# Three slots for past keys and values, x loaded through GpSimd's queue, and a fixed first PSUM bank for two stages of a transformer layer

## The chip, the cores and the metric

One Trainium2 chip, all eight of its cores; each core computes one sequence of the batch and the cores exchange nothing. The metric is the time of one launch on the device in microseconds, that of the slowest core. Lower is better.

## The reference

One layer of a streaming encoder, float32 in and out, on `x` of 8 x 4096 x 1024; 16 meta tokens are put in front and dropped at the end.

```
h = layer_norm(concat(meta, x))
z = h @ w_in                       # 1024 -> 512 + 384 + 256 + 32 + 2048
y_pool = (trailing means over 2/4/8/16 tokens - token) @ pool_w * pool_scale @ p_pool
q = rms_norm(c_q) @ w_uq           # 8 heads, 64 + 32 (rope)
k, v = rms_norm(c_kv) @ w_uk, w_uv # 8 heads, 64 each; the rope key is shared
y_mla = softmax(q k / sqrt(96), causal by chunks of 64) v @ p_mla
t = (g0 * y_pool + g1 * y_mla) @ w_out          # g: sigmoid gates
h = layer_norm(ALPHA * h + t)
a = h @ w_ffn_up                   # 1024 -> 2 * 2816
c = causal depthwise conv of width 3 over a
f = (silu(c_gate) * c_up) @ w_ffn_down
out = layer_norm(ALPHA * h + f)[16:]
```

## The kernel before

A core walks through its sequence in chunks of 512 tokens (`T`), numbered 0 to 7; the meta tokens are chunk -1. After a head that computes chunks -1 and 0, eight periods follow. Period i does the feed-forward part of chunk i, and between its matmuls the attention of chunk i+1.

The parts of a period on TensorE, in the order in which they are issued:

- `front1(i+1)`: transposes of the next chunk's normalized x, and the projections to the latents and the pooling branch.
- `transposes` of chunk i (line L324).
- `period(i)`: 22 x 2 **up** groups of 8 matmuls each (L507), each into one PSUM bank that VectorE empties with the convolution (L988 and L991). After the fourth of them stand the 16 groups of `front2(i+1)`. Then **down** (L523): `half` 0 and 1, each 22 steps over the hidden channels x 4 row blocks, which add up in four banks (4 to 7) until the half is complete; VectorE then empties them (L1023). Between the down matmuls stand the scores (L422) and values (L440) of chunk i+1's attention.
- `merge(i+1)`: four single matmuls of the pooling map, gates and branch projections (L312), and the output projection (L480).

`stage_order` writes out this order by hand. It numbers the dense matmuls n = 0 to 527 (0 to 351 up, 352 to 439 first half of down, 440 to 527 second half), gives each n a weight, and hands out the attention's tokens in proportion to the weight, from n = 356 to 519. Tokens for VectorE stand at fixed n: `xstat`, `xnorm` and `xcast` of row block s of chunk i+2 at 366, 374 and 396 plus 34 s, so `xstat` 2 stands at n = 434, just ahead of the four steps that empty the first half's banks (436 to 439). All engines walk through the same list, and each executes its own share of it in order.

Attention works in items of 128 keys: one score matmul into bank 2 or 3, an exponential on ScalarE (L669), a value matmul into bank 0 or 1. A head has one item of meta keys, 4 per past chunk and 4 of its own chunk: chunk 7 has 8 x 33. When a head is complete, VectorE takes the reciprocal (L924, 3.4 us) and scales (L927). Past keys and values come from device memory in units of two chunks (8 items) into `NK` = 2 slots `kslots`; the sync queue walks through the releases of all slots in TensorE's order, and loads the next unit into the slot that came free: keys (L1233), then values (L1235), on one semaphore per slot. TensorE waits for both before a unit's first score.

PSUM banks are handed out by `Banks`: `take` goes round from `lo` to `hi`, and waits for whoever empties the bank; `span` sets the limits and keeps the place in the round. It is called with (0, 8) when a period starts, (4, 8) at the first down matmul, and (2, 8) ahead of merge.

x arrives in two buffers `xr` (row blocks 0 and 2 in one, 1 and 3 in the other). `load_x` (L590) stands in ScalarE's list: blocks 2 and 3 of chunk i+2 at the tokens `xstat` 2 and 3, blocks 0 and 1 of chunk i+3 after the last token of period i. A load waits until the buffer's former block is cast and stored. GpSimd computes the inverse deviations (L1106, L1109), stores the normalized x as residual (L1117), loads it back (L1127) and stores the output (L1132). Each chunk uses 58 weight units of 512 KB or less, which the sync queue loads into six slots.

Of the kernel before, what the change touches and what calls it, by code (L numbers as in the profile page):

```python
# [13 lines left out]
T = 512  # L14
# [7 lines left out]
NK = 2  # L22
# [52 lines left out]
class Banks:  # L75
# [9 lines left out]

    def take(self, *keys):
        i = self.i
        if i < self.lo or i >= self.hi:
            i = self.lo
        self.i = i + 1 if i + 1 < self.hi else self.lo  # L90
        return i, self.swap(i, *keys)
# [38 lines left out]
def stage_order(i, NT):  # L130


    dense = [("up", jc, br, kc) for jc in range(NFC) for br in range(2) for kc in range(8)]
    dense += [("down", 0, kc, s) for kc in range(NFC) for s in range(4)]
    if i < NT - 1:
        dense += [("down", 1, kc, s) for kc in range(NFC) for s in range(4)]
    else:
        dense += [("down", 1, kc, s) for s in range(4) for kc in range(NFC)]
    more = i + 1 < NT
    attn = list(attn_order(i + 1)) if more else []  # L140
    first, last = 356, len(dense) - 8
    weight = [1.0 if first <= n < last else 0.0 for n in range(len(dense))]
    total = sum(weight)
    marks = {}
    if more:
        marks[2 * 16] = [("front2",)]
        for g in range(4):
            marks[360 + 28 * g] = [("window", g)]
    if i + 2 < NT:
        for s in range(4):  # L150
            marks.setdefault(366 + 34 * s, []).append(("xstat", s))
            marks.setdefault(374 + 34 * s, []).append(("xnorm", s))
            marks.setdefault(396 + 34 * s, []).append(("xcast", s))
# [36 lines left out]
def build_once(NT, table, strict):  # L190
# [17 lines left out]
    with st:  # L208
# [11 lines left out]
        halo = [sb(f"halo{i}", [128, 2 * NFC * 2], F32) for i in range(2)]  # L220
# [34 lines left out]
        halo_v = [t[:].rearrange("p (b c t) -> p b c t", b=2, t=2) for t in halo]  # L255
# [30 lines left out]
        def tensor_program(pe):  # L286
# [6 lines left out]
            def unit(key):  # L293
                used[key[1]].append(key)
                pe.wait_ge(*S.at(("landed", key)))
# [129 lines left out]
            def value(j, k):  # L425
# [9 lines left out]
                elif kind == "past":  # L435
                    V = slot_of(ukey)[:, 1024 + blk * 128:1024 + (blk + 1) * 128]
# [50 lines left out]
            def period(i):  # L487
                down_bank, wd = {}, {}
                banks.span(0, 8)
# [68 lines left out]
            for i in range(NT):  # L558
# [8 lines left out]
                banks.span(2, 8)  # L567
# [4 lines left out]
        def scalar_program(act):  # L572
            def load_x(j, s):
# [149 lines left out]
            def period(i):  # L723
                for tok in ORDER[i]:
# [11 lines left out]
                    elif tok[0] == "xstat":  # L736
                        if tok[1] == 0:
                            load_rope(i + 2)
                        if tok[1] >= 2:
                            load_x(i + 2, tok[1])  # L740
                if i + 3 < NT:
                    load_x(i + 3, 0)
                    load_x(i + 3, 1)
# [7 lines left out]
            load_x(-1, 0)  # L751
            load_rope(-1)
            load_x(0, 1)
            act.wait_ge(*S.at(("landed", "consts")))
            act.wait_ge(*S.at(("half", 0)))
            load_x(0, 0)
            for j in (-1, 0):
                front1(j)
                if j < 0:
                    load_x(0, 2)  # L760
                    load_x(0, 3)
# [4 lines left out]
                if j == 0 and NT > 1:  # L766
                    load_x(1, 0)
                    load_x(1, 1)
                attention(j)
                if j == 0 and NT > 1:  # L770
                    load_x(1, 2)
                    load_x(1, 3)
                merge(j)
            if NT > 2:
                load_x(2, 0)
                load_x(2, 1)
# [317 lines left out]
        def gpsimd_program(pool):  # L1094
# [23 lines left out]

            def load_residual(j, s):
# [69 lines left out]
            mixer_norm(0)  # L1189
            for i in range(NT):  # L1190
# [9 lines left out]
                if i + 2 < NT:  # L1200
                    for s in range(4):
                        input_norm(i + 2, s)
                for s in range(4):
                    output_norm(i, s)
                    if s > 0 and i + 1 < NT:
# [8 lines left out]
        def sync_program(sp):  # L1214
# [11 lines left out]
            def load_past(key):  # L1226
# [3 lines left out]
                if hi == j * T:  # L1230
# [3 lines left out]
                    *S.dma(f"past_in{sl}", ("landedk", key)))  # L1234
# [121 lines left out]
```

## Time and profile before

| | |
|---|---|
| three runs without the profiler | 3011.2, 3140.6, 3153.3 us (median 3140.6) |
| profiled execution, own time | 2999.3 us |
| its span on the slowest core (5) | 2997.8 us; the others 2952.1 to 2997.8 |
| granted TensorE clock, mean | 0.919 to 0.929 of full speed |
| matmuls | 11008 |

The profiled execution is shown everywhere below. The granted clock has two levels in the trace, 1.0 (2.4 GHz) and 0.5 (1.2 GHz). Busy shares of TensorE include the overlap of pipelined matmuls, so the idle time in brackets and the start times tell more than the lengths.

### The profile page before, as it was taken

Reading aid. Unit: us, or ns where it says so; the run is one execution under the profiler, and the core shown is the slowest. Engines: PE = TensorE matmul, PEld = TensorE weight load, DVE = VectorE, ACT = ScalarE, POOL = GpSimd, SP = SyncE. Lnnn points to the kernel's source line nnn. Section 1 sums busy time; section 2 is a strip of 40 time slices with the busy share of each in tenths; the row PEclk is TensorE's granted clock in tenths of the full one; section 3 lists DMA queues with packets and bytes.
Section 4 is the critical chain, followed back from the end, with each engine's and each line's share of the span. In section 5 each row is a group of like instructions: output and inputs, shape, how many; then the busy total and the mean of one; then the engine's idle time right before and its main releaser. Section 6 shows DMA issues by size and latency. Waiting matters only on the chain.

```text
span 2997.8 us, 42174 instructions; the slowest of 8 cores (2952.1 to 2997.8 us)
## 1 busy us (share of the span) xinstructions
PE 2397.5 (80%) x11008; PEld 1008.7 (34%) x11008; DVE 1794.1 (60%) x2516; ACT 1484.1 (50%) x2919; POOL 253.7 (8%) x490
## 2 busy tenths in 40 slices
PE   0055549989988997898889997888988889788795
PEld 0021214434433443334333442334423344233342
DVE  2226417887786777557854786446844478321785
ACT  0024205552666266625576367744577545677151
POOL 2111101201000100010000100000000010000100
PEclk9996779999989998999899998899989999799898
DMA  9999883455434543454345553454534445233442
GB/s 158 148 227 175 138 156 110 145 164 182 156 108 143 188 154 108 125 199 138 106 132 139 187 165 94 118 154 148 169 96 118 128 166 169 64 90 88 169 141 78
DMA packets 131825, 422.71 MB, mean 141 GB/s; under 512 B 16000, under 2 KB 23424, under 8 KB 130736
## 3 DMA queue, kind: packets, MB, share of 16 engines
q1 hardware_dynamic: 103904, 303.87, 33.9%
q0 software_dynamic: 20320, 94.94, 14.9%
q10 hardware_dynamic: 7376, 21.19, 2.4%
q8 instruction: 105, 1.72, 0.2%
q14 instruction: 120, 0.98, 0.1%
HBM read 401.43 MB, written 77.92 MB: 160 GB/s over the span
## 4 chain that ended last, share of the span: by engine, by line
PE 45%; DVE 19%; DMA 15%; issue 11%; ACT 6%; another core or an unknown queue 2%; POOL 1%; DVEq 1%; SPq 0%; ACTq 0%; POOLq 0%
PE ps L312 17%; DVE sb_cc L988 7%; PE ps L523 7%; PE ps L422 7%; PE ps L440 6%; DMA sb_kslot<-kvv 5%; DMA sb_wslot<-wtb 5%; DVE sb_cc L991 4%; PE ps L480 3%; ACT sb_pt L669 3%; PE ps L507 3%; DMA sb_xr<-x 2%; DMA res<-sb_xr 2%; DVE sb_rec L924 2%
## 5 line engine op out<-in xcount | busy, mean ns | idle before, releaser
L669 ACT ACTIVATE sb_pt<-ps 128x512 bf16<-128x512 f32 (+5 forms) x1224 | 678.0, 561 | 247.4 <-PE ps L422 196.1
L507 PE MATMUL ps<-sb_hTh,sb_wslot 128*128 128x512 bf16 x2816 | 618.0, 381 | 1.6 <-DVE sb_hTh L980 1.2
L523 PE MATMUL ps<-sb_wslot,sb_arena 128*128 128x512 bf16 x1408 | 519.3, 401 | 118.9 <-DVE sb_cc L991 89.6
L312 PE MATMUL ps<-sb_hTx,sb_wslot 128*128 128x512 bf16 (+2 forms) x1872 | 416.8, 372 | 116.9 <-DMA sb_wslot<-wtb 73.4
L924 DVE RECIPROCAL sb_rec<-ps 64x512 f32<-64x512 f32 (+1 forms) x72 | 217.0, 3014 | 406.4 <-PE ps L440 404.4
L422 PE MATMUL ps<-sb_qa,sb_kslot 96*128 96x512 bf16 x896 | 361.5, 404 | 67.9 <-DMA sb_kslot<-kvv 45.3
L507 PEld LDWEIGHTS ps<-sb_hTh,sb_wslot 128*128 128x128 bf16 x2816 | 274.5, 98 | 336.3 <-issue 16.0
L440 PE MATMUL ps<-sb_pt,sb_kslot 128*128 128x512 bf16 x896 | 355.1, 396 | 0.0
L714 ACT ACTIVATE sb_cc<-ps,sb_consts 128x512 f32<-128x512 f32 x352 | 273.3, 776 | 142.0 <-DVE sb_arena L1005 102.1
L312 PEld LDWEIGHTS ps<-sb_hTx,sb_wslot 128*128 128x128 bf16 (+1 forms) x1872 | 174.0, 102 | 336.6 <-issue 163.2
L991 DVE SCALAR_TENSOR_TENSOR sb_cc<-ps,sb_consts,sb_cc 128x510 f32<-128x510 f32 x352 | 263.4, 748 | 38.4 <-DVE sb_cc L988 2.3
L988 DVE SCALAR_TENSOR_TENSOR sb_cc<-ps,sb_consts,sb_cc 128x511 f32<-128x511 f32 x352 | 262.8, 747 | 36.6 <-ACT sb_cc L714 35.7
L691 ACT ACTIVATE sb_cc<-ps,sb_consts 128x512 f32<-128x512 f32 (+1 forms) x144 | 92.4, 644 | 316.8 <-PE ps L312 302.3
L523 PEld LDWEIGHTS ps<-sb_wslot,sb_arena 128*128 128x128 bf16 x1408 | 140.1, 100 | 256.7 <-issue 176.1
L720 ACT ACTIVATE sb_cc<-sb_cc 128x512 f32<-128x512 f32 x176 | 111.1, 631 | 182.5 <-DVE sb_cc L997 182.4
L422 PEld LDWEIGHTS ps<-sb_qa,sb_kslot 96*128 96x128 bf16 x896 | 89.6, 100 | 298.8 <-issue 279.6
L312 PE MATMUL ps<-sb_cn,sb_wslot 128*128 128x512 bf16 (+1 forms) x288 | 70.9, 384 | 138.1 <-DMA sb_wslot<-wtb 70.6
L1106 POOL TENSOR_SCALAR sb_stat<-sb_stat 128x1 f32<-128x1 f32 (+1 forms) x98 | 58.7, 599 | 1386.2 <-DVE sb_stat L793 1384.2
L480 PE MATMUL ps<-sb_wslot,sb_arena 128*128 128x512 bf16 (+1 forms) x528 | 120.0, 386 | 22.4 <-DMA sb_wslot<-wtb 20.8
L1005 DVE TENSOR_TENSOR sb_arena<-sb_cc 128x512 bf16<-128x512 f32 x176 | 120.2, 683 | 11.9 <-ACT sb_cc L720 11.9
L790 DVE BATCH_NORM_STATS2 sb_stat<-sb_xr 128x6 f32<-128x512 f32 (+1 forms) x33 | 22.8, 692 | 173.0 <-DMA sb_xr<-x 172.4
L440 PEld LDWEIGHTS ps<-sb_pt,sb_kslot 128*128 128x128 bf16 x896 | 90.4, 101 | 83.8 <-issue 20.7
(103 smaller groups left out, 2323.0 us busy)
## 6 DMA issues: line engine op xcount, KB each, us to landing
sb_wslot<-wtb SPq DMA_DIRECT2D x454, 512.0 KB, 4.1
wtb<-wts POOLq DMA_DIRECT2D x54, 512.0 KB, 29.8
sb_kslot<-kvv SPq DMA_DIRECT2D x96, 256.0 KB, 4.9
sb_kslot<-kvk SPq DMA_DIRECT2D x96, 192.0 KB, 3.6
sb_xr<-x ACTq DMA_DIRECT2D x32, 512.0 KB, 6.9
res<-sb_xr POOLq DMA_DIRECT2D x32, 512.0 KB, 5.6
sb_htm<-res POOLq DMA_DIRECT2D x32, 512.0 KB, 7.3
out<-sb_htm POOLq DMA_DIRECT2D x32, 512.0 KB, 4.5
```

The source lines that it names most:

```text
L312: ins = pe.matmul(ps[b][0:lhsT(i).shape[1], 0:Tt], lhsT=lhsT(i), rhs=rhs(i), start=i == 0, stop=i == n - 1)
L422: pe.matmul(ps[b][0:M, n0:Tt], lhsT=K, rhs=qa[0:96, h * T + n0:h * T + Tt], start=True, stop=True).then_inc(*S.up("pe_scored", ("s", j, k)))
L440: pe.matmul(ps[o][:, n0:Tt], lhsT=V, rhs=pt[k % NP][0:M, n0:Tt], start=first, stop=last).then_inc(*S.up("pe_valued", ("pv", j, k)))
L480: ins = pe.matmul(ps[b][0:R, :], lhsT=arena[:, (8 + kc) * T + s * 128:(8 + kc) * T + s * 128 + R], rhs=wo[kc // 4][:, (kc % 4) * 512:(kc % ...
L507: ins = pe.matmul(ps[b][:, :], lhsT=wu[:, kc * 256 + br * 128:kc * 256 + (br + 1) * 128], rhs=hTh[:, kc * T:(kc + 1) * T], start=kc == 0, ...
L523: ins = pe.matmul(ps[b][:, :], lhsT=arena[:, kc * T + s * 128:kc * T + (s + 1) * 128], rhs=wd[kc // 4][:, (kc % 4) * 512:(kc % 4 + 1) * 51 ...
L669: act.activation(out=p[0:M, n0:Tt], in_=ps[2 + k % 2][0:M, n0:Tt], func=AF.Exp, scale=ATTN_SCALE).then_inc(*S.up("act_exped", sig))
L714: act.activation(out=c[:, 0:T], in_=p[:, :], func=AF.Identity, bias=cst(C_CB + ch), scale=cst(C_CW + 88 + ch)).then_inc(*S.up("act_conv", ...
L924: dve.reciprocal(out=rec[0:64, 0:Tt], in_=o[64:128, 0:Tt]).then_inc(*S.up("dve_attn", ("rec", j, h)))
L988: dve.scalar_tensor_tensor(out=c[:, 1:T], in0=p[:, 0:T - 1], scalar=cst(C_CW + 44 + ch), in1=c[:, 1:T], op0=ALU.mult, op1=ALU.add).then_in ...
L991: dve.scalar_tensor_tensor(out=c[:, 2:T], in0=p[:, 0:T - 2], scalar=cst(C_CW + ch), in1=c[:, 2:T], op0=ALU.mult, op1=ALU.add).then_inc(*S. ...
L1005: dve.tensor_tensor(out=arena[:, jc * T:(jc + 1) * T], in0=cv[d][:, 0:T], in1=cv[4 + d][:, 0:T], op=ALU.mult).then_inc(*S.up("dve_glu", (" ...
```

## The change

Four edits, made together.

1. `NK` is 3: a third slot for past keys and values. Its room comes from `halo0`, which becomes a part of `oT`. Keys and values of a slot have a semaphore each; the first score of a unit waits for the keys alone, its first value matmul for the values.
2. `load_x` for chunks 2 to 7 moves from ScalarE's list to GpSimd's: block 2 right behind the storing of block 1, block 3 behind that of block 2, block 0 of the next chunk behind that of block 3, block 1 of the next chunk behind the first output block. ScalarE keeps the loads of the head (`load_first_x`).
3. A new method `Banks.start` also sets the next bank: a period starts with bank 0 (the first one with bank 2), a merge with bank 2.
4. The weight of n = 440 to 443, the first four matmuls of down's second half, is 3.

What is computed stays the same.

```diff
-NK = 2
+NK = 3
+    def start(self, lo, hi, i):
+        self.lo, self.hi, self.i = lo, hi, i
-    weight = [1.0 if first <= n < last else 0.0 for n in range(len(dense))]
+    weight = [(3.0 if 440 <= n < 444 else 1.0) if first <= n < last else 0.0 for n in range(len(dense))]
...
-                pe.wait_ge(*S.at(("landed", key)))
+                pe.wait_ge(*S.at(("landedk" if key[1] == "kv" else "landed", key)))
...
+                    if blk == 0:
+                        pe.wait_ge(*S.at(("landed", ukey)))
                     V = slot_of(ukey)[:, 1024 + blk * 128:1024 + (blk + 1) * 128]
...
-                banks.span(0, 8)
+                banks.start(0, 8, 2 if i == 0 and NT > 1 else 0)
...
-                banks.span(2, 8)
+                banks.start(2, 8, 2)
...
-                        if tok[1] >= 2:
-                            load_x(i + 2, tok[1])
-                if i + 3 < NT:
-                    load_x(i + 3, 0)
-                    load_x(i + 3, 1)
...
+            def load_x(j, s):
+
+                before = (j, s - 2) if s >= 2 else (j - 1, s + 2)
+                pool.wait_ge(*S.at(("rstored",) + before))
+                pool.wait_ge(*S.at(("hb", "in") + before))
+                pool.dma_start(out=xr[s % 2][:, :], in_=x_d[j * T + s * 128:j * T + (s + 1) * 128, :]).then_inc(
+                    *S.dma(f"x_next{s % 2}", ("xin", j, s)))
...
                         input_norm(i + 2, s)
+                        if s in (1, 2):
+                            load_x(i + 2, s + 1)
+                        elif s == 3 and i + 3 < NT:
+                            load_x(i + 3, 0)
                 for s in range(4):
                     output_norm(i, s)
+                    if s == 0 and i + 3 < NT:
+                        load_x(i + 3, 1)
...
-                    *S.dma(f"past_in{sl}", ("landedk", key)))
+                    *S.dma(f"past_keys_in{sl}", ("landedk", key)))
```

How the lists move, at three places. A number behind a name is the buffer's or the bank's.

TensorE at the switch from up to down in the sixth period, before (`sb_arena` holds the hidden channels, `x8` is a group of eight):

```order
L507 MATMUL ps2<-sb_hTh,sb_wslot4 128x512 x8
L507 MATMUL ps3<-sb_hTh,sb_wslot4 128x512 x8
L507 MATMUL ps4<-sb_hTh,sb_wslot5 128x512 x8
L507 MATMUL ps5<-sb_hTh,sb_wslot5 128x512 x8
L523 MATMUL ps6<-sb_wslot0,sb_arena 128x512
L523 MATMUL ps7<-sb_wslot0,sb_arena 128x512
L523 MATMUL ps4<-sb_wslot0,sb_arena 128x512
L523 MATMUL ps5<-sb_wslot0,sb_arena 128x512
L523 MATMUL ps6<-sb_wslot0,sb_arena 128x512
L422 MATMUL ps2<-sb_qa,sb_kmeta 16x512
L422 MATMUL ps3<-sb_qa,sb_kslot0 128x512
L523 MATMUL ps7<-sb_wslot0,sb_arena 128x512
```

and with the change:

```order
L512 MATMUL ps0<-sb_hTh,sb_wslot4 128x512 x8
L512 MATMUL ps1<-sb_hTh,sb_wslot4 128x512 x8
L512 MATMUL ps2<-sb_hTh,sb_wslot5 128x512 x8
L512 MATMUL ps3<-sb_hTh,sb_wslot5 128x512 x8
L528 MATMUL ps4<-sb_wslot0,sb_arena 128x512
L528 MATMUL ps5<-sb_wslot0,sb_arena 128x512
L528 MATMUL ps6<-sb_wslot0,sb_arena 128x512
L528 MATMUL ps7<-sb_wslot0,sb_arena 128x512
L528 MATMUL ps4<-sb_wslot0,sb_arena 128x512
L425 MATMUL ps2<-sb_qa,sb_kmeta 16x512
L425 MATMUL ps3<-sb_qa,sb_kslot0 128x512
L528 MATMUL ps5<-sb_wslot0,sb_arena 128x512
```

The last four up groups, which VectorE empties last, stood in banks 2 to 5 and now stand in 0 to 3. The four down groups now take the banks of older groups, and the first two scores the banks of the two youngest.

VectorE around the end of down's first half in the fourth period, before (`sb_htm` are the row blocks to which down's banks are added, `sb_rec` and `sb_oT` end a head of the attention):

```order
L790 BN_STATS sb_stat<-sb_xr0 128x6
L791 BN_STATS sb_stat<-sb_xr0 128x6
L793 BN_AGGR sb_stat<-sb_stat 128x2
L1023 SCALAR_TENSOR_TENSOR sb_htm0<-sb_htm0,ps6 128x512
L1023 SCALAR_TENSOR_TENSOR sb_htm1<-sb_htm1,ps7 128x512
L1023 SCALAR_TENSOR_TENSOR sb_htm2<-sb_htm2,ps4 128x512
L924 RECIPROCAL sb_rec<-ps1 64x512
L927 TENSOR_TENSOR sb_oT<-ps1,sb_rec 64x512
L1023 SCALAR_TENSOR_TENSOR sb_htm3<-sb_htm3,ps5 128x512
```

and with the change:

```order
L787 BN_STATS sb_stat<-sb_xr0 128x6
L788 BN_STATS sb_stat<-sb_xr0 128x6
L790 BN_AGGR sb_stat<-sb_stat 128x2
L1020 SCALAR_TENSOR_TENSOR sb_htm0<-sb_htm0,ps4 128x512
L1020 SCALAR_TENSOR_TENSOR sb_htm1<-sb_htm1,ps5 128x512
L1020 SCALAR_TENSOR_TENSOR sb_htm2<-sb_htm2,ps6 128x512
L1020 SCALAR_TENSOR_TENSOR sb_htm3<-sb_htm3,ps7 128x512
L921 RECIPROCAL sb_rec<-ps1 64x512
L924 TENSOR_TENSOR sb_oT<-ps1,sb_rec 64x512
```

The end of a head stood between the third and the fourth bank and now stands behind all four.

GpSimd while x of a chunk is normalized, with the change (`res` is the residual in device memory; before, the same rows without the two of line L1121):

```order
L1103 TENSOR_SCALAR sb_stat<-sb_stat 128x1
L1106 TENSOR_TENSOR sb_stat<-sb_stat,sb_expo 128x1
L1114 DMA res<-sb_xr1 128x1024
L1121 DMA sb_xr0<-x 128x1024
L1103 TENSOR_SCALAR sb_stat<-sb_stat 128x1
L1106 TENSOR_TENSOR sb_stat<-sb_stat,sb_expo 128x1
L1114 DMA res<-sb_xr0 128x1024
L1121 DMA sb_xr1<-x 128x1024
L1103 TENSOR_SCALAR sb_stat<-sb_stat 128x1
L1106 TENSOR_TENSOR sb_stat<-sb_stat,sb_expo 128x1
```

Each load of x is issued right behind the storing of the block before it.

## Rows read from the trace of the kernel before

**Rows 1.** Page, part 1: busy us (share of the span) xinstructions, per engine.
```profile
PE 2397.5 (80%) x11008; PEld 1008.7 (34%) x11008; DVE 1794.1 (60%) x2516; ACT 1484.1 (50%) x2919; POOL 253.7 (8%) x490
```

**Rows 2.** Page, part 4: the chain that ended last, shares of the span by engine.
```profile
PE 45%; DVE 19%; DMA 15%; issue 11%; ACT 6%; another core or an unknown queue 2%; POOL 1%; DVEq 1%; SPq 0%; ACTq 0%; POOLq 0%
```

**Rows 3.** Waits, whole span: who <- whom: us in total, times, longest us.
```profile
DVE sb_stat L790 <- DMA sb_xr<-x: 172.4, 16, 31.1
...
PE ps L523 <- DVE sb_cc L991: 89.6, 28, 9.5
...
PE ps L422 <- DMA sb_kslot<-kvv: 45.3, 33, 3.1
...
PE ps L523 <- DVE sb_htm L1023: 28.8, 11, 6.6
...
PE ps L312 <- DVE sb_htm L1023: 25.8, 13, 3.7
```

**Rows 4.** Timeline of the sync queue, then of TensorE, 2303 to 2309 us: start, length, instruction [idle].
```profile
2303.46 0.42 SPq L1235 DMA_DIRECT2D sb_kslot<-kvv  x1
...
2308.85 0.47 PE L422 MATMUL ps<-sb_qa,sb_kslot 96*128 96x512 bf16 x1 [1.89 <-DMA sb_kslot<-kvv]
```

**Rows 5.** TensorE in ten windows: start:end length, busy (xmatmuls), granted clock, DMA; sum.
```profile
1267.90:1274.70 6.80, 6.12 (x15) 0.50 0.26 76
...
2643.50:2646.90 3.40, 3.40 (x9) 0.50 0.20 57
sum 51.00, PE 46.10; mean PE 4.61
```

**Rows 6.** All engines in one window: PE, PEld, DVE, ACT, POOL, clock, DMA.
```profile
2291.00:2306.00 15.00, 14.20 (x60) 5.04 (x60) 4.64 (x3) 13.06 (x26) 0.00 (x0) 1.00 0.42 103
```

**Rows 7.** Timelines, third period: POOL, ACT's queue, DVE, PE.
```profile
1205.78 0.63 POOL L1117 DMA_DIRECT2D res<-sb_xr  x1 [1.94 <-DVE sb_xr L809]
...
1217.93 0.34 ACTq L590 DMA_DIRECT2D sb_xr<-x  x1
...
1223.17 0.69 DVE L790 BATCH_NORM_STATS2 sb_stat<-sb_xr 128x6 f32<-128x512 f32 x1 [9.97 <-DMA sb_xr<-x]
...
1225.69 0.59 PE L523 MATMUL ps<-sb_wslot,sb_arena 128*128 128x512 bf16 x1 [4.47 <-DVE sb_htm L1023]
```

**Rows 8.** Timelines, first period: DVE, PE.
```profile
628.45 0.69 DVE L790 BATCH_NORM_STATS2 sb_stat<-sb_xr 128x6 f32<-128x512 f32 x1 [2.00 <-DMA sb_xr<-x]
...
630.89 0.59 PE L523 MATMUL ps<-sb_wslot,sb_arena 128*128 128x512 bf16 x1 [5.98 <-DVE sb_htm L1023]
```

**Rows 9.** TensorE in five windows, columns as in group 5.
```profile
916.40:926.60 10.20, 6.75 (x16) 0.50 0.04 13
...
sum 34.00, PE 24.36; mean PE 4.87
```

**Rows 10.** DMA: issues of the page's part 6; landing of line L1127's copies.
```profile
sb_xr<-x ACTq DMA_DIRECT2D x32, 512.0 KB, 6.9
...
DMA to landing us min/median/max: 4.2/7.2/10.5
```

**Rows 11.** Timelines, sixth period, switch from up to down: PE, ACT.
```profile
2180.36 1.01 PE L523 MATMUL ps<-sb_wslot,sb_arena 128*128 128x512 bf16 x2 [1.53 <-DVE sb_cc L991]
...
2183.37 1.07 ACT L669 ACTIVATE sb_pt<-ps 16x512 bf16<-16x512 f32 x2
```

**Rows 12.** Timelines, last period, the same switch: DVE, PE.
```profile
2931.61 0.75 DVE L991 SCALAR_TENSOR_TENSOR sb_cc<-ps,sb_consts,sb_cc 128x510 f32<-128x510 f32 x1
...
2934.60 0.58 PE L523 MATMUL ps<-sb_wslot,sb_arena 128*128 128x512 bf16 x1 [8.19 <-DVE sb_cc L991]
...
2940.49 4.84 PE L523 MATMUL ps<-sb_wslot,sb_arena 128*128 128x512 bf16 x14 [1.52 <-DVE sb_cc L991]
```

**Rows 13.** Timelines, end of the sixth period: DVE, PE.
```profile
2365.07 2.48 DVE L1023 SCALAR_TENSOR_TENSOR sb_htm<-sb_htm,ps 128x512 f32<-128x512 f32 x4
...
2365.90 0.38 PE L312 MATMUL ps<-sb_pmin,sb_poolw 128*128 128x512 bf16 x1 [3.68 <-DVE sb_htm L1023]
```

More of the change, by code:

```diff
@@ L219, in build_once @@
         vmeta = sb("vmeta", [128, 1024], BF16)
-        halo = [sb(f"halo{i}", [128, 2 * NFC * 2], F32) for i in range(2)]
+        halo1 = sb("halo1", [128, 2 * NFC * 2], F32)
         hadd = sb("hadd", [128, 2 * NFC * 2], F32)
@@ L254, in build_once @@
         hbn = [qa[:, s * D:(s + 1) * D] for s in range(4)]
-        halo_v = [t[:].rearrange("p (b c t) -> p b c t", b=2, t=2) for t in halo]
+        halo_v = [t.rearrange("p (b c t) -> p b c t", b=2, t=2) for t in (oT[:, 0:8 * NFC].bitcast(F32), halo1[:])]
         hadd_v = hadd[:].rearrange("p (b c t) -> p b c t", b=2, t=2)
@@ L572, in scalar_program, with load_first_x @@
         def scalar_program(act):
-            def load_x(j, s):
+            def load_first_x(j, s):
                 if j < 0:
@@ L750, in scalar_program @@
             act.dma_start(out=consts[:], in_=consts_d).then_inc(*S.dma("consts_in", ("landed", "consts")))
-            load_x(-1, 0)
+            load_first_x(-1, 0)
             load_rope(-1)
-            load_x(0, 1)
+            load_first_x(0, 1)
             act.wait_ge(*S.at(("landed", "consts")))
             act.wait_ge(*S.at(("half", 0)))
-            load_x(0, 0)
+            load_first_x(0, 0)
             for j in (-1, 0):
@@ L759, in scalar_program @@
                 if j < 0:
-                    load_x(0, 2)
-                    load_x(0, 3)
+                    load_first_x(0, 2)
+                    load_first_x(0, 3)
                 latent_norm(j)
@@ L766, in scalar_program @@
                 if j == 0 and NT > 1:
-                    load_x(1, 0)
-                    load_x(1, 1)
+                    load_first_x(1, 0)
+                    load_first_x(1, 1)
                 attention(j)
                 if j == 0 and NT > 1:
-                    load_x(1, 2)
-                    load_x(1, 3)
+                    load_first_x(1, 2)
+                    load_first_x(1, 3)
                 merge(j)
-            if NT > 2:
-                load_x(2, 0)
-                load_x(2, 1)
             for i in range(NT):
@@ L1189, in gpsimd_program @@
             mixer_norm(0)
+            if NT > 2:
+                load_x(2, 0)
+                load_x(2, 1)
             for i in range(NT):
```

## The prediction

> **What bounds the kernel.** I read the page first: busy shares, then the shares of the chain that ended last. TensorE is busy for 80% of the span, VectorE for 60%, ScalarE for 50% [rows 1], and no other engine has more than 19% of the chain against TensorE's 45% [rows 2]. So the time is TensorE's work plus what TensorE loses while idle or while its clock is halved. The list of waits says for whom it idles. Four of its entries are touched by the change: past keys and values 45.3 us in 33 waits, the emptying of down's banks (L1023) 28.8 us in 11 ahead of down matmuls and 25.8 us in 13 ahead of L312, and the convolution (L991) 89.6 us in 28 [rows 3]. VectorE in turn waits 172.4 us for x, 16 times [rows 3]; that is a cost only where TensorE waits behind it. The timelines say which places these are, and windows laid on the clock's low stretches say what each stall costs beyond itself.
>
> **A third slot and separate waits.** With two slots a unit is loaded while one other unit, 8 items, is worked off. In the sixth period the values were issued at 2303.46 and TensorE went on at 2308.85, 5.4 us later, having idled 1.89 us [rows 4]. A third slot lets the same load start a whole unit earlier. In an undisturbed stretch TensorE starts 60 matmuls in 15.00 us [rows 6], 0.25 us each; an item is two of them and, in this period, some 0.7 of down, so 0.68 us, and a unit 5.4 us, almost three times the idle time. So all 33 waits should go; the longest is 3.1 us [rows 3]. Not all of their time comes back, because ScalarE is close behind: in the same stretch it is busy 13.06 of 15.00 us, 87% [rows 6]. I take four fifths of 45.3: **36 us**, bounds 20 (ScalarE catches up in the stalls, and its debt remains) and 45.
>
> A stall also halves the clock. Ten low stretches follow such stalls or lie among them, 51.0 us in sum, TensorE busy in 46.1 of them [rows 5]; the first and the last hold 15 and 9 matmuls, all ten 120. At 0.25 us each 120 take 30 us. The loss on top of the idle time is 46.1 - 30 = 16 us. I take **12 us**, bounds 0 and 16: one of the ten, 13.6 us long, has another cause too. The undisturbed stretch has micro-waits (14.20 us busy of 15.00) and stays at clock 1.00 [rows 6], which is why I believe that the clock stays up when the long stalls go. The Trainium skill, "TensorE: Matmul & The Clock Gate", section "A second HAM failure mode: psum-queue depth-cycling", says that going round the PSUM banks with short idle times is enough to make the clock swing; by that rule the clock terms here and below would be zero and the sum 19 us smaller (it is part of the first rival), and the trace so far disagrees.
>
> **x through GpSimd's queue.** In the third period GpSimd stored block 1 at 1205.78; ScalarE reached its load of block 2 only at 1217.93; VectorE, idle for 9.97 us, got x at 1223.17; and since the emptying of down's first half stands behind that block in VectorE's list, TensorE stood 4.47 us at the first matmul of the second half [rows 7]. With the change the load is issued at about 1206.5. A copy of the same size in GpSimd's queue lands in 4.2 to 10.5 us, median 7.2, against 6.9 in ScalarE's [rows 10], so x is there at about 1213.7, just as VectorE comes to it (1223.17 - 9.97 = 1213.2). The first period differs: x was late by only 2.00 us, VectorE was late by itself, and TensorE stood 5.98 us [rows 8]. I leave 4.5 us of that standing. In the fourth to sixth period the end of a head, 4 us of VectorE, also moves from between the banks to behind them. Of 28.8 us I take **22 us**, bounds 15 and 28. The heavier weight of n = 440 to 443 helps here, since it puts attention work where the bank may still be missing. The low-clock stretches behind these stalls last 34.0 us, busy 24.4, with 60 matmuls (16 in the longest) [rows 9]: 24.4 - 15 = 9.4, of which I take **7 us**, bounds 0 and 9. The rest of the 172.4 us costs nothing: the head's share stays where it is (its loads are not moved), and block 3 has nobody waiting behind it.
>
> ScalarE loses 24 DMA issues of 0.34 us [rows 7], 8 us, half of them inside attention: **2 us**, bounds 0 and 8. GpSimd gains them; at the 0.63 us of its own store [rows 7] that is 15 us on an engine busy for 8% [rows 1], hidden between its other steps, 0 us. Its waits ahead of a load are for stores and casts issued one or two blocks before, over 20 us earlier in the third period, so they hold up no deviation behind them. If that cover were gone, each load would delay one deviation by the rest of a landing.
>
> **The banks.** In the last period the four down groups waited for the four youngest up groups: the first began at 2934.60 after 8.19 us idle, the fourth at 2940.49 [rows 12]. Now they wait for the four before those. The youngest of these was emptied at 2931.61 + 0.75 = 2932.4 [rows 12], so the fourth down group begins 8 us earlier, and no attention stands in its way: **7.5 us**, bounds 5 and 8. In the other seven periods a score stands behind five down matmuls and now wants the next to youngest bank, so TensorE stops again almost at once. What moves is the first exponential: it began at 2183.37, after a last down group that began at 2180.36 [rows 11]; with the score out of the way of that group it can begin some 0.8 us earlier. 7 x 0.8 is **5 us** (rounded down), bounds -14 and +14, since the score could also come 2 us later, one up group of VectorE, or earlier. The other rotation inside a ring of six or eight banks changes nobody's distance to the former user.
>
> Ahead of merge TensorE waited 3.68 us for down's banks in the sixth period [rows 13]. Two of the four pooling matmuls now go ahead into banks 2 and 3, but the third still waits for the emptying that begins at 2365.07 [rows 13]. Two matmuls in each of 7 periods, 0.4 us: **3 us**, bounds 0 and 4. This wait, late next, stays.
>
> The weight has a price: for four dense matmuls the attention is three times as dense, some five items for each of them in the late periods. By rows 6 ScalarE needs 0.87 x 0.68 = 0.59 us for an item, 2.95 us for five, TensorE for these and the dense one 11 x 14.20 / 60 = 2.6 us. Four times 0.35 us in three periods: **-4 us**, bounds -10 and 0.
>
> **Sum.** 36 + 12 + 22 + 7 + 2 + 7.5 + 5 + 3 - 4 = 90.5 us. The profiled execution took 2999.3 us (span 2997.8), so 2908.8 us, a ratio of 0.970. The bounds add up to gains of 16 and 132 us, ratios of 0.995 and 0.956. The three runs shown have a median of 3140.6 us, 4.7% above the profiled execution, and their lowest is 3011.2. My time is for such a median: 3140.6 x 0.970 = **3046 us**.
>
> **Rivals.**
> *ScalarE takes the waits' place* (0.25). For it: 87% busy in the undisturbed stretch [rows 6]. Against it: TensorE is at 95% there. Then the slots give 18 instead of 36, the clock terms nothing, and the sum is 53 us: ratio 0.982, 3085 us.
> *The third slot does not do what it says* (0.05). The sync queue loads slots in the order of TensorE's releases; if a weight load stood ahead of each unit and waited, the load would begin no earlier. Against it: the releases come in one order for both kinds, and the values were issued within a unit. The sum would be 42 us, 3096 us.
> *x comes late in GpSimd's queue* (0.04), the slower side. The place is blocks 2 and 3, one ahead of the end of down's first half and one behind it, 12 loads in six periods, with a lead of 1213.2 - 1206.4 = 6.8 us in the third. Late x holds up VectorE, and TensorE behind it. With landings of 20 us each, 13.2 us late, it would cost 12 x 13.2 = 158 us against 90 gained: ratio 1.023, 3212 us. It decides from landings of about 19 us; the slowest of 33 in that queue took 10.5 [rows 10]. The Trainium skill, "SBUF — State Buffer", section "A bandwidth-pool intuition that's wrong (but worth ruling out)", has the mechanism: GpSimd writes the descriptors of its DMAs itself, and cannot while VectorE runs a copy in a mode that takes both ports, as a cast of x may; its example goes from about 620 to 3100 ns, which as an estimate is 2.5 us per load and 30 us over the 12. By the landings in rows 10 that has not been seen to matter.
>
> **Chances.** The forecast has 0.63, ScalarE 0.25, the idle slot 0.05, late x 0.04, and 0.03 is left for a slower outcome that I do not see. A difference of 2% is about what a measurement of this kernel can tell from none; it is 60 us here. Forecast, and a little of the second case: faster 0.64; the second and third: within 2% 0.30; slower 0.06. The range goes from 2880, the upper bound of the gain on a run like the lowest, to 3105, a gain of 34 us on the median: 2999.3 - 34 over 2999.3 is 0.989. It is wide because the runs shown differ by 142 us among themselves.
>
> **What would show it.** Waits of L422 (then L425) for kslot: near 0 of 45.3. VectorE's wait for x in the periods: below 1 us in place of 2 to 17. Emptying ahead of down's second half: below 8 us in sum of 28.8, most of it in the first period. Low clock: none of the short stretches inside attention, but still the long one after each up part. In the last period the fourth down group starts within 6.5 us of the end of up. The prediction is wrong if TensorE waits more for L669 by what it waits less for slots, if landings of x exceed 12 us, or if the clock falls as often as before.

## The result

| | before | with the change |
|---|---|---|
| runs, us | 3011.2, 3015.3, 3140.6, 3153.3 | 2877.7, 2880.4, 2881.2, 3105.6 |
| median, us | 3078.0 | 2880.8 |

In some executions of either kernel the cores' clock is lower throughout; the upper two of the first row and the uppermost of the second are such, the medians of the table mix them in, and every comparison below leaves them out. The ratio of the others is 0.956, 95% interval 0.953 to 0.959 (2880.4 us against 3013.3, 133 us less). The first experiment runs the change again: ratio 0.957 (0.953 to 0.962), 2874.1 us against 2998.4 of the kernel before on the same chip, 124 us less. The trace shown is from there. In it, line numbers of TensorE's and VectorE's work have moved: L425 is the score (L422 before), L445 the value, L528 down, L1020 the emptying of down's banks, L988 the last step of the convolution, L674 the exponential.

The page, part 1, answers to [rows 1], and part 4 to [rows 2]:

```profile
PE 2364.5 (82%) x11008; PEld 1000.5 (35%) x11008; DVE 1793.8 (62%) x2516; ACT 1482.2 (52%) x2919; POOL 259.4 (9%) x514
...
PE 51%; DVE 19%; issue 11%; DMA 9%; ACT 6%; another core or an unknown queue 2%; POOL 1%; DVEq 1%; ACTq 0%; POOLq 0%; SPq 0%
```

The work is the same; GpSimd has 24 instructions more, its loads of x. DMA's share of the chain has fallen from 15% to 9%, TensorE's has risen from 45% to 51%. The list of waits (total us, times, longest) answers to [rows 3]:

```profile
PE ps L425 <- DVE sb_cc L988: 41.9, 14, 5.2
...
PE ps L528 <- DVE sb_cc L988: 32.2, 21, 1.7
...
PE ps L315 <- DVE sb_htm L1020: 22.9, 13, 3.2
...
PE ps L528 <- DVE sb_htm L1020: 3.3, 2, 2.9
```

There is no wait for kslot left, of 45.3 us. Ahead of down's second half 3.3 us are left of 28.8. Ahead of merge 22.9 are left of 25.8. The wait for the convolution has split: 32.2 us stand ahead of down matmuls and 41.9 ahead of the first two scores, 74.1 in place of 89.6. Together these four entries have fallen from 189.5 to 100.3 us, by 89.2. TensorE's wait for the exponentials, by which ScalarE would show that it has taken the waits' place, is nearly the same before and with the change:

```profile
PE ps L422 <- ACT sb_pt L669: 21.2, 43, 2.2
```
```profile
PE ps L425 <- ACT sb_pt L674: 23.1, 37, 2.4
```

TensorE from the end of the up part to the end of down, period by period: start:end length, busy (xmatmuls), granted clock, DMA. Before, the first, third, sixth and last period:

```profile
580.70:668.00 87.30, 74.68 (x320) 0.90 0.46 129
...
1149.50:1285.60 136.10, 109.55 (x449) 0.87 0.40 109
...
2166.30:2362.20 195.90, 162.68 (x640) 0.92 0.39 102
...
2926.40:2980.20 53.80, 41.06 (x177) 0.87 0.21 69
sum 1132.80, PE 931.30; mean PE 116.41
```

and with the change:

```profile
576.10:659.40 83.30, 74.14 (x322) 0.90 0.49 145
...
1128.20:1248.00 119.80, 104.30 (x449) 0.93 0.45 128
...
2092.10:2267.70 175.60, 156.34 (x642) 0.95 0.44 116
...
2809.90:2856.10 46.20, 41.01 (x176) 0.93 0.24 81
sum 1019.20, PE 902.43; mean PE 112.80
```

These stretches hold 113.6 of the 122.8 us by which the spans differ (2997.8 and 2875.0). The first period gains least (4.0 us), the third 16.3, the sixth 20.3, the last 7.6. TensorE's busy time in them falls by 29 us with the same work, and over the whole span by 33.0 (2397.5 to 2364.5); its idle time, the rest of the span, falls by 89.8. The section on the prediction comes back to the 33 us.

In the third period, GpSimd and TensorE, against [rows 7]:

```profile
1180.41 0.63 POOL L1114 DMA_DIRECT2D res<-sb_xr  x1 [9.93 <-DVE sb_xr L806]
1181.05 0.53 POOL L1121 DMA_DIRECT2D sb_xr<-x  x1
...
1192.51 0.38 PE L528 MATMUL ps<-sb_wslot,sb_arena 128*128 128x512 bf16 x1
1192.72 0.38 PE L425 MATMUL ps<-sb_qa,sb_kslot 96*128 96x512 bf16 x1
```

x is issued 0.64 us behind the store, and TensorE goes on through the end of the first half without a break. VectorE waited for x 3.1 us in all periods together, 2.7 of them once, in the second period.

### The profile page after: what moved, and what is told of

The parts are those of the page before. It is cut to its first block, busy times and chain, and to the rows that moved or that the text cites. A ratio compares the mean times of both kernels' runs of the same rounds, so it can differ in the third digit from the quotient of the medians.

```text
span 3104.1 us, 42301 instructions; the slowest of 8 cores (3066.7 to 3104.1 us)
## 1 busy us (share of the span) xinstructions
PE 2699.9 (87%) x11008; PEld 1093.9 (35%) x11008; DVE 1804.6 (58%) x2516; ACT 1495.9 (48%) x2919; POOL 259.2 (8%) x514
## 4 chain that ended last, share of the span: by engine, by line
PE 77%; DMA 8%; DVE 7%; issue 4%; ACT 3%; another core or an unknown queue 2%; POOL 1%; DVEq 0%; ACTq 0%; POOLq 0%; SPq 0%
PE ps L512 20%; PE ps L315 20%; PE ps L528 11%; PE ps L425 10%; PE ps L445 10%; PE ps L485 4%; DMA sb_wslot<-wtb 4%; DMA res<-sb_xr 2%; DVE sb_cc L985 2%; PE ps L327 1%; DVE sb_cc L988 1%; DVE sb_rec L921 1%; DMA wtb<-wts 1%; ACT sb_pt L674 1%
## 5 line engine op out<-in xcount | busy, mean ns | idle before, releaser
L674 ACT ACTIVATE sb_pt<-ps 128x512 bf16<-128x512 f32 (+5 forms) x1224 | 671.0, 560 | 236.7 <-PE ps L425 219.7
L512 PE MATMUL ps<-sb_hTh,sb_wslot 128*128 128x512 bf16 x2816 | 731.0, 430 | 1.2 <-DVE sb_hTh L977 1.2
L315 PE MATMUL ps<-sb_hTx,sb_wslot 128*128 128x512 bf16 (+2 forms) x1872 | 481.7, 414 | 112.2 <-DMA sb_wslot<-wtb 70.6
L528 PE MATMUL ps<-sb_wslot,sb_arena 128*128 128x512 bf16 x1408 | 568.1, 440 | 0.3 <-DVE sb_htm L1020 0.3
L512 PEld LDWEIGHTS ps<-sb_hTh,sb_wslot 128*128 128x128 bf16 x2816 | 301.4, 108 | 421.6 <-issue 385.2
L425 PE MATMUL ps<-sb_qa,sb_kslot 96*128 96x512 bf16 x896 | 392.9, 438 | 28.7 <-ACT sb_pt L674 18.5
L445 PE MATMUL ps<-sb_pt,sb_kslot 128*128 128x512 bf16 x896 | 395.3, 441 | 0.0
L315 PEld LDWEIGHTS ps<-sb_hTx,sb_wslot 128*128 128x128 bf16 (+1 forms) x1872 | 189.2, 110 | 380.1 <-issue 348.8
L985 DVE SCALAR_TENSOR_TENSOR sb_cc<-ps,sb_consts,sb_cc 128x511 f32<-128x511 f32 x352 | 262.8, 747 | 55.6 <-ACT sb_cc L719 45.4
L988 DVE SCALAR_TENSOR_TENSOR sb_cc<-ps,sb_consts,sb_cc 128x510 f32<-128x510 f32 x352 | 263.4, 748 | 38.4 <-DVE sb_cc L985 2.3
L528 PEld LDWEIGHTS ps<-sb_wslot,sb_arena 128*128 128x128 bf16 x1408 | 148.9, 106 | 169.5 <-issue 156.9
L425 PEld LDWEIGHTS ps<-sb_qa,sb_kslot 96*128 96x128 bf16 x896 | 93.0, 104 | 236.6 <-issue 234.0
L712 ACT ACTIVATE sb_halo<-ps 128x2 f32<-128x2 f32 x308 | 52.6, 171 | 224.4 <-PE ps L512 224.1
L485 PE MATMUL ps<-sb_wslot,sb_arena 128*128 128x512 bf16 (+1 forms) x528 | 142.0, 439 | 20.1 <-DMA sb_wslot<-wtb 20.1
L445 PEld LDWEIGHTS ps<-sb_pt,sb_kslot 128*128 128x128 bf16 x896 | 96.6, 108 | 120.8 <-issue 109.1
```

The lines of the kernel that those rows point to most:

```text
L315: ins = pe.matmul(ps[b][0:lhsT(i).shape[1], 0:Tt], lhsT=lhsT(i), rhs=rhs(i), start=i == 0, stop=i == n - 1)
L425: pe.matmul(ps[b][0:M, n0:Tt], lhsT=K, rhs=qa[0:96, h * T + n0:h * T + Tt], start=True, stop=True).then_inc(*S.up("pe_scored", ("s", j, k)))
L445: pe.matmul(ps[o][:, n0:Tt], lhsT=V, rhs=pt[k % NP][0:M, n0:Tt], start=first, stop=last).then_inc(*S.up("pe_valued", ("pv", j, k)))
L485: ins = pe.matmul(ps[b][0:R, :], lhsT=arena[:, (8 + kc) * T + s * 128:(8 + kc) * T + s * 128 + R], rhs=wo[kc // 4][:, (kc % 4) * 512:(kc % ...
L512: ins = pe.matmul(ps[b][:, :], lhsT=wu[:, kc * 256 + br * 128:kc * 256 + (br + 1) * 128], rhs=hTh[:, kc * T:(kc + 1) * T], start=kc == 0, ...
L528: ins = pe.matmul(ps[b][:, :], lhsT=arena[:, kc * T + s * 128:kc * T + (s + 1) * 128], rhs=wd[kc // 4][:, (kc % 4) * 512:(kc % 4 + 1) * 51 ...
```

## Experiments

Every kernel was timed in rounds with the kernel before on one chip, in three groups. The first (the change again, without the banks, without the slots, without the loads) had a kernel before of 2998.4 us; the second (all weights 1, the slots alone, the stall of known size, the attention later) one of 2997.1; the third (the halves of the slots, ScalarE relieved) one of 2992.3. Times are medians. The change itself was timed in the first group only, so a difference between it and a kernel of another group carries 1 to 6 us from the groups; the ratios do not.

### The change again

No edit.

> The change once more, unaltered, for a profile in which TensorE's clock is as in the profile of before. Measured before: ratio 0.956 to the kernel before, 133 us of 3011, where the sum of my terms was 90.5 and the sum of their upper bounds 132. Theory A (every stall comes back whole): waits of L425 for kslot 0, waits ahead of L528 for L1020 under 8 us, low-clock stretches inside attention gone, mean clock about 0.935; the wait of L528 for the convolution (L988) as before, 80 to 90 us, because VectorE is no faster. Theory B (the banks give far more than I said): that wait falls to 50 us or less.

Measured: 2874.1 us. On slots, x and the low clock theory A holds; the wait for the convolution fell by 15.5 us, which is neither the 0 of theory A nor the 40 of theory B. The entry of L528 alone, 32.2 us, is below B's 50, but 41.9 us of the rest have only changed their place, from a down matmul to a score.

### One part taken out at a time

Without the fixed first banks:

```diff
-                banks.start(0, 8, 2 if i == 0 and NT > 1 else 0)
+                banks.span(0, 8)
...
-                banks.start(2, 8, 2)
+                banks.span(2, 8)
```

> The change without the fixed first banks: both calls of start are span again, all else as changed. My sum had 7.5 + 5 + 3 = 15.5 us for the banks, upper bounds 27. Theory A (slots and their clock give what the sum lacks): 15 to 27 us above the change (ratio to the kernel before 0.961 to 0.965). Theory B (the banks give what the sum lacks): 50 to 60 us above it (ratio 0.973 to 0.976).

Measured: 2889.9 us, ratio 0.963 (0.959 to 0.967), 15.8 us above the change. Theory A by its range; theory B falls. The wait for the convolution is back where it was before, in place and in size:

```profile
PE ps L528 <- DVE sb_cc L988: 89.6, 28, 9.5
```

With two slots and one wait:

```diff
-NK = 3
+NK = 2
...
-                pe.wait_ge(*S.at(("landedk" if key[1] == "kv" else "landed", key)))
+                pe.wait_ge(*S.at(("landed", key)))
...
-                    if blk == 0:
-                        pe.wait_ge(*S.at(("landed", ukey)))
...
-                    *S.dma(f"past_keys_in{sl}", ("landedk", key)))
+                    *S.dma(f"past_in{sl}", ("landedk", key)))
```

> The change with two slots and one wait for keys and values, all else as changed. My sum had 36 + 12 = 48 us for the slots, upper bounds 61. Theory A: 61 us or more above the change (ratio 0.976 or more), with the 33 waits of 45 us back, and the low-clock stretches behind them. Theory B: about 45 us above it (ratio 0.970). If ScalarE had taken the waits' place, 25 us or less (0.964).

Measured: 2931.7 us, ratio 0.977 (0.972 to 0.983), 57.6 us above the change. Its list of waits:

```profile
PE ps L425 <- DMA sb_kslot<-kvv: 45.2, 28, 4.3
```

The 45.2 us are back, and the time rose by 57.6: every microsecond of these stalls counted once, and a quarter of one, 12.4 us in all, on top. By time that is 3 us short of theory A and 13 above theory B; it is not the 25 us of a ScalarE that takes the waits' place.

With x in ScalarE's list again:

```diff
+                        if tok[1] >= 2:
+                            load_x(i + 2, tok[1])
+                if i + 3 < NT:
+                    load_x(i + 3, 0)
+                    load_x(i + 3, 1)
...
-                        if s in (1, 2):
-                            load_x(i + 2, s + 1)
-                        elif s == 3 and i + 3 < NT:
-                            load_x(i + 3, 0)
...
-                    if s == 0 and i + 3 < NT:
-                        load_x(i + 3, 1)
```

> The change with x loaded by ScalarE's list again, all else as changed. My sum had 22 + 7 + 2 = 31 us for x, weight and issues together, upper bounds 45. Theory A: 30 to 45 us above the change (ratio 0.966 to 0.971), with 7 to 17 us of VectorE's wait for x back in each period. Theory B: 20 to 30 us, since the heavier weight of n = 440 to 443 still covers a part.

Measured: 2915.6 us, ratio 0.971 (0.968 to 0.975), 41.5 us above the change: theory A. VectorE waits for x and TensorE for VectorE:

```profile
DVE sb_stat L795 <- DMA sb_xr<-x: 165.7, 16, 31.7
...
PE ps L528 <- DVE sb_htm L1028: 29.9, 7, 7.0
```

TensorE's wait is 26.6 us longer than in the change, and it comes at 7 places; the heavier weight covers nothing of it. 15 us more than the wait were lost.

With all weights 1:

```diff
-    weight = [(3.0 if 440 <= n < 444 else 1.0) if first <= n < last else 0.0 for n in range(len(dense))]
+    weight = [1.0 if first <= n < last else 0.0 for n in range(len(dense))]
```

> The change with all weights 1, all else as changed. My sum had -4 us for the heavier weight, bounds -10 and 0. Theory A (stalls come back whole, and the weight helps): 5 to 10 us above the change, with waits ahead of L528 for L1020 of 8 us or more instead of 3.3, and the end of a head back between the banks in three periods. Theory B (as in my sum, the weight costs): 4 us below the change.

Measured: 2880.8 us, ratio 0.962 (0.960 to 0.964), 6.7 us above the change, which was measured in another group; the wait for L1020 rose as well:

```profile
PE ps L528 <- DVE sb_htm L1020: 10.0, 6, 3.9
```

10.0 instead of 3.3 us: theory A. The two intervals overlap (0.957 reaches to 0.962), so the gain rests on the trace as much as on the time; there the wait is 10.0 or 10.1 us on every one of the eight cores, against 3.3 to 4.0 with the change. The weight gives some 6 us; it does not cost 4.

The four differences add up to 121.6 us, against 124.3 for the whole: the parts hardly depend on each other.

### The slots alone, and in two halves

The kernel before with the third slot and separate waits, and with one of the two.

> The kernel before with the third slot and the separate waits alone. Theory A (each part gives the same alone as in company): 55 to 60 us below the kernel before, ratio 0.980 to 0.982, as taking it out of the change cost 58. Theory B (the slots only pay once x no longer holds up VectorE in the same stretch): 40 us or less, ratio 0.987 or more; the rest of the gain is one of company.

Measured: 2936.0 us, ratio 0.981 (0.978 to 0.983), 61.1 us below the kernel before. Theory A.

> The kernel before with two slots, but a semaphore each for keys and values, the score waiting for the keys alone. The whole edit on the slots gave 61 us alone. Theory A (the third slot is what counts): the values are issued only 0.4 us behind the keys and land about 1 us later, so of 33 waits of 1.4 us on average about 1 us each goes, 25 to 40 us with the clock that they cost: ratio 0.987 to 0.992. Theory B (landing of the keys is as late): 10 us or less, 0.997 or more.

Measured: 2945.5 us, ratio 0.985 (0.982 to 0.988), 46.8 us below: more than either theory said. Its list of waits, keys at the score and values at the value matmul:

```profile
PE ps L422 <- DMA sb_kslot<-kvk: 13.2, 13, 2.1
...
PE ps L442 <- DMA sb_kslot<-kvv: 1.4, 3, 0.6
```

I had counted the gap between the two landings only. But the first value matmul of a unit also comes two items behind its first score, so the values have over a microsecond more, and are nearly always there.

> The kernel before with three slots, keys and values still on one semaphore. Theory A: the load starts a unit earlier and nothing is left to wait for: 55 to 61 us, ratio 0.980 to 0.982, the same as the whole edit, so the separate waits give nothing on top. Theory B: 20 us or more are left to the separate waits, ratio 0.987 or more.

Measured: 2936.7 us, ratio 0.983 (0.980 to 0.986), 55.6 us below, and no wait for kslot. That is theory A. Either half gives most of the whole: 46.8 and 55.6 against 61.1. The third slot alone would have done as far as this can be told, since its interval overlaps that of the whole.

### A stall of known size

```diff
                 dve.wait_ge(*S.at(("xin", j, s)))
+                if j >= 2 and s == 2:
+                    for n in range(9):
+                        dve.bn_stats(out=st_("in", s, 0, 6, 128), in_=xr[0][:, 0:512]).then_inc(*S.up("dve_stat", ("extra", j, n)))
+                        dve.wait_ge(*S.at(("extra", j, n)))
                 statistics(j, "in", s, xr[s % 2])
```

> The change with nine extra L787 statistics (0.7 us each and a wait, some 7 us) on VectorE ahead of xstat 2 in the six periods that have one; their results are overwritten. It puts a stall of TensorE of known size where late x used to put one. Theory A (a stall costs its own length and then a stretch of low clock on top, and ScalarE gives nothing of it back): waits ahead of L528 for L1020 rise from 3.3 us to 25 to 35 us, the low-clock stretches by 40 us or more, and the time by 1.3 to 1.6 times the added wait. Theory B (four fifths come back, as my sum had it, and the clock does not care): the time rises by 0.8 of the added wait.

Measured: 2905.3 us, ratio 0.970 (0.967 to 0.973), 31.2 us above the change.

```profile
PE ps L528 <- DVE sb_htm L1024: 24.3, 6, 10.0
```

The wait rose by 21.0 us and the time by 31.2, 1.5 times as much. The wait is just below theory A's 25 to 35 us; the other figures are A's, and B is refuted. The low clock rose too. With two levels, 1.0 and 0.5, a mean clock c over a span S means 2 (1 - c) S of low clock. The slowest core of each profile, in the order before, the change, x in ScalarE's list, the stall of known size:

```profile
core 5: 2997.8 us, clock 0.919
```
```profile
core 7: 2875.0 us, clock 0.933
```
```profile
core 4: 2914.0 us, clock 0.922
```
```profile
core 0: 2903.3 us, clock 0.925
```

That is 486, 385, 455 and 435 us. The extra statistics brought 50 us of it, late x 70, and the whole change took away 100. As an estimate, a microsecond at low clock cost (31.2 - 21.0) / 50 = 0.2 us here, and (41.5 - 26.6) / 70 = 0.2 with late x; VectorE's own delay may be a part of both. These are figures of one core each; on the mean of the eight cores the low clock rose by 42 us here and by 44 with late x.

### The attention started later

```diff
-    first, last = 356, len(dense) - 8
+    first, last = 396, len(dense) - 8
```

> The change with the attention's first token at n = 396 instead of 356, nothing else moved. Up to there only down matmuls stand on TensorE, whose banks are the oldest now, so they can run while VectorE is still emptying the last four up groups. In the change TensorE waits 74 us in sum at this switch (41.9 ahead of the first scores, 32.2 ahead of L528), and 17 to 24 us at low clock follow in each of seven periods. Theory A (TensorE's stalls set the time, ScalarE has room): the wait ahead of the first scores goes, 60 to 90 us below the change, ratio about 0.93. Theory B (ScalarE takes its place, since the attention has 132 in place of 172 steps to spread over): no gain in the last two periods and 20 to 30 us in all.

Measured: 2871.9 us, ratio 0.960 (0.957 to 0.963): no difference from the change that can be told. Theory A said 60 to 90 us less and theory B 20 to 30, so neither holds. The wait ahead of the scores is gone; L528 keeps its own 32.0 us for the convolution, and waits 10.1 us in place of 3.3 for the emptying of down's first half:

```profile
PE ps L528 <- DVE sb_cc L988: 32.0, 21, 1.7
...
PE ps L528 <- DVE sb_htm L1020: 10.1, 4, 5.1
```

and the mean clock of its slowest core is 0.946, 310 us of low clock in place of 385. Yet nothing was gained. TensorE's idle time fell by 25.8 us, but its busy time rose by 16.7, from 2364.5 to 2381.2, with the same matmuls:

```profile
PE 2381.2 (83%) x11008; PEld 1002.1 (35%) x11008; DVE 1793.0 (63%) x2516; ACT 1474.3 (51%) x2919; POOL 263.4 (9%) x514
```

The wait for the exponentials is 24.9 us in place of 23.1, so ScalarE has not visibly taken the place either. The exponentials of the last chunk, 264 of them, in the change and in this kernel (start:end length, ScalarE busy, clock):

```profile
2469.00:2649.20 180.20, 157.35 (x296) 0.96 0.34 93
```
```profile
2465.30:2640.00 174.70, 151.50 (x296) 0.99 0.34 89
```

ScalarE is busy 87% in both, an item takes 0.68 and 0.66 us, and the attention begins about when it did. So the stall at the switch is not what sets the end of the period. What is left is the attention behind it, whose pace hardly moves; that it sets the end was concluded and not tried by an experiment of its own.

### ScalarE relieved

The zeroing behind the exponential of an own block goes, and the value matmul is split:

```diff
+                if kind == "own":
+                    pe.matmul(ps[o][:, n0:n0 + 64], lhsT=V[0:64, :], rhs=pt[k % NP][0:64, n0:n0 + 64], start=first, stop=False)
+                    n0 += 64
...
-                if kind == "own":
-                    act.wait_ge(*S.at(("e", j, k)))
-                    act.memzero(p[64:128, n0:n0 + 64]).then_inc(*S.up("act_exped", ("p", j, k)))
```

> The change without ScalarE's zeroing of half of a 64-column block (L678, 256 x 0.23 = 59 us in all): the value matmul of an own block is split into one of 64 keys by 64 columns and one of the rest, which gives the same result. TensorE gets 256 short matmuls. Theory A (ScalarE has room, as the slots' stalls coming back whole suggests): 10 us or less either way. Theory B (an attention item's pace is set by ScalarE and TensorE together, 0.7 us where each needs 0.6): a good part of the 59 us comes back, 20 to 40 us, ratio 0.944 to 0.950.

Measured: 2874.8 us, ratio 0.961 (0.958 to 0.963), whose interval overlaps that of the change: nothing. The page's part 1:

```profile
PE 2386.2 (83%) x11264; PEld 1014.1 (35%) x11264; DVE 1793.3 (62%) x2516; ACT 1425.3 (50%) x2663; POOL 259.6 (9%) x514
```

ScalarE has 57 us less to do, TensorE 22 us more busy time, and the time is the same. Theory A by its number; it does not show that ScalarE has room where past blocks follow each other, since the zeroing stands only at a head's end.

> The same with the attention's first token at n = 396. Starting it there took away 42 us of TensorE's waits and 72 us of low clock, and yet gave nothing. Theory A (the later start is worthless by itself): the same as without it, within 5 us. Theory B (ScalarE took the place of the waits there): with ScalarE relieved the later start gives 10 to 25 us on top, ratio 0.935 to 0.945.

Measured: 2867.4 us, ratio 0.958 (0.955 to 0.961), 7.4 us below the one above. Both theories are half met: 7 us are over A's 5 and under B's 10. It is the lowest time of all kernels run, but its kernel before was the fastest too: 0.958 against the 0.957 of the change, so no gain over the change is shown.

## Why the prediction was off

The sign and the places of the gain were as forecast, except for the sign of the weight; the size was not: 90.5 us in the sum, 133 in the first comparison and 124 in the second, a ratio of 0.970 against 0.956 and 0.957. Three steps of the sum failed: the four fifths of the slots' stalls, the price put on the low clock, and the weight. The time I gave, 3046 us, is 0.970 of a median that stood 4.7% above the profiled execution; the sum itself led to 2908.8. That the measured median of 2880.8 still lies in the range, at its very bottom, is owed to that width and is luck.

- **Slots: 36 + 12 = 48, measured 58 out of the change and 61 alone.** The step that failed is the four fifths. I took ScalarE's 87% as a sign that a part of each stall would be given back to it; the 45.2 us of waits came back whole. The 12 us beyond them were right: 57.6 - 45.2 = 12.4. All 33 waits went, as said.
- **x: 22 + 7 + 2 = 31, measured 41.5.** The wait fell by 25.5 us, 3.5 more than taken, because the first period kept 2.9 instead of 4.5 and of the others only the last kept something, 0.4. One wait of VectorE for x, 2.7 us, is over the 1 us that I gave. The larger miss is what comes on top of the wait: 14.9 us, for which I had 7 and 2. With late x six low stretches of 10.2 to 13.7 us stand right behind the six stalls, 65 us in sum, where the change has one of 6.8; the windows that I took from the kernel before were 3.4 to 10.2 us long. So I had looked at the right places, but 29.9 us of waits had nearly twice the low clock behind them that 28.8 us had before. Why, no run tells. The third period as an example, with late x and before:

```profile
1208.70:1218.94 10.24, 8.76 (x22) 0.50 0.07 25
```
```profile
1223.60:1230.40 6.80, 4.71 (x11) 0.50 0.03 11
```

- **Low clock in all.** My two terms made 19 us. All stretches at 0.50 taken together, in the kernel before (54 of them), with the change (39) and with the attention started later (43), length and TensorE's busy time:

```profile
sum 487.40, PE 292.12; mean PE 5.41
```
```profile
sum 386.02, PE 221.05; mean PE 5.67
```
```profile
sum 310.88, PE 198.93; mean PE 4.63
```

With the change 101 us of low clock went, and TensorE had been busy in 71 of them. A 128x512 matmul starts 0.43 us after the one before it at low clock (2111.04 and 2111.47 us) and 0.22 at high (2621.77 and 2621.99), so half of the 71, some 35 us as an estimate, is what the same work took longer there, and the whole span's busy time did fall by 33.0. That closes the account: 89.8 us of idle time and 33.0 of busy time are the 122.8 by which the spans differ, against 71.5 and 19 in my sum. The fifteen short stretches that I had priced lost 72 of their 85 us; the other 30 us of low clock, at the switches and outside of the eight stretches shown above, I had not counted. Averaged over the eight cores, 85 us of idle time and 25 of busy time make 110. That the busy time fell by the clock is an inference from one execution of each kernel. With the attention started later another 75 us of low clock went, but only 22 of these had been busy.
- **Banks: 7.5 + 5 + 3 = 15.5, measured 15.8.** The last period gained 7.6, and the wait ahead of merge fell by 2.9. That leaves some 5 us for the switches of the other seven periods; my term there had bounds of -14 and +14, so that it was hit is luck. In these periods the stop moved from the down groups to the scores, as forecast:

```profile
2098.22 1.01 PE L528 MATMUL ps<-sb_wslot,sb_arena 128*128 128x512 bf16 x2 [1.74 <-DVE sb_cc L988]
2104.09 0.58 PE L425 MATMUL ps<-sb_qa,sb_kmeta 96*16 96x512 bf16 x1 [4.86 <-DVE sb_cc L988]
2106.20 0.58 PE L425 MATMUL ps<-sb_qa,sb_kslot 96*128 96x512 bf16 x1 [1.53 <-DVE sb_cc L988]
```

- **Weight: -4, measured about +6.** The sign was wrong. I priced ScalarE's extra time in the late periods; that the same tokens keep TensorE busy while a bank is missing I had named in the part on x, without a term for it. The trace of the kernel without the weight has 6.7 us more waiting there.
- **The rivals.** ScalarE did not take the waits' place (the wait for its exponentials went from 21.2 to 23.1 us). The third slot did what it says, though the separate waits alone would have given three quarters. x did not come late: its 24 loads in GpSimd's queue landed like this, and VectorE waited 3.1 us for them in all:

```profile
DMA to landing us min/median/max: 4.0/6.4/10.2
```

The median is 6.4 us against 6.9 from ScalarE's queue [rows 10]. So the mechanism told in the Trainium skill, "SBUF — State Buffer", section "A bandwidth-pool intuition that's wrong (but worth ruling out)", cost nothing that is seen here. The short idle times while going round the banks stayed, as the scores still use two banks in turn, and yet the low clock fell by 101 of 487 us when stalls of one to ten microseconds went. By the rule in the Trainium skill, "TensorE: Matmul & The Clock Gate", section "A second HAM failure mode: psum-queue depth-cycling", the low clock would have stayed as it was, and the trace disagrees. For the 386 us that are left no run tells what holds them.

What stays open: what sets an item's pace in the last chunk, 0.68 us in the change, when ScalarE and TensorE need about 0.6 each. Taking work from ScalarE, stalls from TensorE, or both, brought it to 0.66, 0.66 and 0.65. Two score banks couple the engines closely; that this is the cause was not tried, since all eight banks are in use.

## What to carry to other kernels

In this kernel the slots' stalls in the middle of the busiest engine's work came back whole when their cause went, though another engine was busy for 87% of the stretch around them; a share that is given back wants a row that shows the other engine ending the wait. But not every stall is worth its length: 41.9 us of waits ahead of the scores went with the later start, and the time stayed. Take one stall away, or add one of known size, before the sum relies on it. Count the low clock over the whole span, and price it by the time for which the engine is busy in it. And look for the load that an engine's list issues only when that engine gets there: moved to a queue that is idle, behind the step that frees its buffer, it cost nothing and gave 41 us here.

## What was not expected of the hardware

Low clock stands far from the long stalls too. One stall of 1.89 us [rows 4] was followed by a stretch of 3.4 us in the kernel before, and with the change one of 6.8 us stands at the end of a head where the longest idle time before it was 0.40 us:

```profile
2309.00:2312.40 3.40, 3.40 (x9) 0.50 0.27 80
```
```profile
2560.37 0.38 PE L425 MATMUL ps<-sb_qa,sb_kslot 96*128 96x512 bf16 x1 [0.40 <-ACT sb_pt L674]
```
```profile
2560.65:2567.48 6.83, 6.83 (x17) 0.50 0.07 24
```

Nine extra statistics in six periods came with 50 us more of it for 21 us of waiting. And low clock is cheaper than its length says: 75 us less of it, with the attention started later, came with no gain that can be told, as TensorE was idle in most of them.
